# Loading each stage's first data in the stage before it, and three reorderings, in a hybrid RWKV-7 and differential-attention layer

## The chip, the core and the metric

The kernel runs on one NeuronCore of a Trainium2 chip. TensorE (PE) multiplies matrices into PSUM, VectorE (DVE) and ScalarE (ACT) work elementwise and read PSUM, GpSimd (POOL) works elementwise on SBUF, and SyncE (SP) issues nearly all DMAs. The metric is the device time of one execution in microseconds (us); lower is better. All data are float32.

## The reference, cut to what matters

Two sequences of 512 and 2048 tokens go through one layer, each by itself. The kernel lays them one after the other: 2560 tokens, 20 chunks of 128.

```python
u = rmsnorm(h, norm_pre);  proj = u @ w_in
c = centred_conv(proj[..., :o0], conv_w, conv_b)           # 3 taps
y_rw = rwkv7_mixer(c, ...) * silu(proj[..., o0:o1])        # 8 heads, both directions
y_da = diff_attention_mixer(q, k, v, ...) * silu(proj[..., o4:])
h = h + concat([y_rw, y_da]) @ w_out
e = rmsnorm(p @ ple_proj, ple_norm)
return h + sigmoid(h @ ple_gate_w + ple_gate_b) * e

# diff_attention_mixer: 4 heads, two score maps (m = 0, 1) each
s = q_m @ k_m.T - slope[head] * |qpos - kpos|
att = softmax(s[m=0]) - lam * softmax(s[m=1]);  o = att @ v
lam = exp(sum(lv[0]*lv[1])) - exp(sum(lv[2]*lv[3])) + lam_init
```

## The kernel before

Seven stages run one after the other. Each is a `Phase`, at whose end all engines meet at a barrier (L44). Within a stage every engine has its own instruction stream, in the order in which the program writes it; semaphores tie the streams together. DMAs are issued by SP in the order of its stream, except in the chain stage, where ACT issues some.

- **conv** (0 to 671 us): norm, transposes, the first projection, the taps and the packs for the recurrence. At its end SP stores packs and 64x64 "corner" blocks `ab` for each of 20 columns; ACT fills the one buffer `ab` only when the stores of the column before have landed (L374 to L379).
- **rest** (671 to 1415 us): 20 tiles `t` of 128 tokens. PE makes five products of 512 columns each (u = 0, 1: q and k; 2: v; 3, 4: the two gates) into four PSUM banks `tm` in turn, 16 matmul instructions each, and then transposes q and k of tile t-1. ACT evicts u = 0 to 2 and takes tanh(x/2) of 3 and 4. DVE makes the gate, (tanh + 1) * x, from the tanh in SBUF and x in the PSUM bank (`gate`, L896), so PE may reuse a gate's bank only after DVE. Beside that DVE inverts the 64x64 triangular blocks of the recurrence (`solve`, L856): pairs of TensorTensor instructions, L873 (product of a column and a row into `tmp`) and L875 (add into `tt`). All operands of both lie in SBUF. The solve is cut in 54 pieces, three per tile, so it is spread over tiles 0 to 17. When the last block is done, ACT copies it turned (L830) before it evicts tile 18. POOL only clears buffers.
- **unit** (1415 to 2191 us): 80 units (4 head pairs, 20 chunks), software-pipelined by one. On PE, body `n` is scores(n+1, d=0), transposes, joined(n), scores(n+1, d=1), applied(n), inner(n+1), outputs(n). Scores go to two banks `sc`, which `masked` on DVE (L1125) multiplies by a mask into SBUF; scores of d = 1 reuse the banks, and inner needs both masks. DVE's body is masked(n+1, 0), two copies of joined (L1142), masked(n+1, 1), products(n+1), and then for h = 0, 1 the sums of outputs(n) (L1154, L1157).
- **chain** (2191 to 2256 us): 20 sequential steps over chunks; SP loads carries, ACT loads and stores `ysum`.
- **short attention** (2256 to 2334 us): 512 tokens, 4 query blocks of 4 heads, 16 steps in one line; below h counts them through. **Long attention** (2334 to 3026 us): 2048 tokens, 16 blocks of 4 heads. Each starts by loading the identity, the lambda rows, q, K and V, and makes its distance table `wide` (iota on POOL, L1468; one DVE instruction, L1523) and lambda on DVE and ACT.
- **output** (3026 to 3743 us): 20 tiles: transposes of y, mixing on DVE, product with w_out, the embedding branch, the gate product. It starts by loading rows, w_out and the first tiles; L1857 are its transposes, L1863 its products.

One step of the attention, with the streams in their order:

- PE body h: tb(h), the transposes of the combined attention (L1607), after DVE's combine(h); PV(h) (L1615), after ACT evicted tb(h); scores(h+3) (L1592), into the two banks `at_g`, after DVE's reduce(h+2) has read them.
- DVE body h: combine(h) (reciprocal, factor, L1559), after ACT's second exp of h; reduce(h+2) (L1544 for each map, then the negated maxima L1549), after scores(h+2).
- ACT body h: evict tb(h) (L1502), exp(h+1, second map), exp(h+2, first map) (L1486), then the output o(h) from PV(h) (L1511).

Short attention has NB = 1 block of 512 columns in a row of scores, long attention NB = 4.

Of the kernel before, what the change touches and what calls it, by code (L numbers as in the profile page):

```python
# [18 lines left out]
P = 128  # L19
# [79 lines left out]
def conv_phase(nc, w, x_pair, tokens, sequences, x_d, norm_pre, w_in, ident_d, uT_d, packs, ablk, w_up, a_up, vectors, table, full):  # L99
# [10 lines left out]
    with Phase(nc, "cv") as ph:  # L110
# [41 lines left out]
            "pk_stored", "ab_stored", "step")}  # L152
        block = ph.ctx.enter_context(nc.Block())
# [34 lines left out]
        def _(sp):  # L188
# [35 lines left out]
            def store_corners(k):  # L224
                b, g = k // G, k % G
                sp.wait_ge(s["am_evac"], 2 * k + 2)
                for d in range(2):
                    for h in range(2):
                        sp.dma_start(ab_v[g][d][h][b], ab[:, d, h, :, :]).then_inc(s["ab_stored"], 16)
# [67 lines left out]
        def _(act):  # L297
# [77 lines left out]
            def corner(k, h):  # L375
                act.wait_ge(s["am_ready"], k + 1)
                if k:
                    act.wait_ge(s["ab_stored"], 64 * k)
                nc.scalar.copy(ab[:, :, h, :, :], am[h][:, :].rearrange("p (d q t) -> p d q t", d=2, q=NQ)).then_inc(s["am_evac"], 1)  # L379
# [312 lines left out]
def rest_phase(nc, w_in_place, first_u, tokens, uT_d, w_in, q_gain, k_gain, ident_d, q_kT, v_tok, gates, ablk, tblk, nblk):  # L692
# [7 lines left out]
    with Phase(nc, "rs") as ph:  # L700
# [6 lines left out]
        gains = ph.sb("gains", [P, 5])  # L707
        ident = ph.sb("ident", [P, P])
# [7 lines left out]
            "w2", "w3", "w4", "const", "gains_ready", "u_in0", "u_in1", "tm_ready", "tm_act", "tm_dve", "qk_sq", "qk_sum", "qk_mean", "qk_root",  # L716
# [24 lines left out]
        def _(sp):  # L741
# [10 lines left out]
            def store_tok(t):  # L752
                sp.wait_ge(s["tm_act"], 5 * t + 3)
                sp.dma_start(v_v[t], tok_out[t % 2][:, 0, :]).then_inc(s[f"tok_stored{t % 2}"], 16)
                sp.wait_ge(s["tm_dve"], 2 * t + 2)
# [44 lines left out]
        def _(pool):  # L800
            for j in range(NJ):
# [4 lines left out]
                nc.gpsimd.memset(tt[j % 2][:, :, :].rearrange("p s t -> p (s t)")[:, ::B + 1], 1.0).then_inc(s["cleared"], 1)  # L806

        @block.scalar
        def _(act):
# [14 lines left out]
            for t in range(NT + 2):  # L824
# [8 lines left out]
                for u in range(5):  # L833
# [15 lines left out]
                    else:  # L849
                        nc.scalar.activation(tok_out[t % 2][:, u - 2, :], tm[n % 4][:, :], ACT.Tanh, scale=0.5).then_inc(s["tm_act"], 1)  # L850
# [3 lines left out]
        def _(dve):  # L854
# [41 lines left out]
            def gate(t, u):  # L896
                n = 5 * t + u
                dve.wait_ge(s["tm_act"], n + 1)
                nc.vector.scalar_tensor_tensor(tok_out[t % 2][:, u - 2, :], tok_out[t % 2][:, u - 2, :], 1.0, tm[n % 4][:, :],  # L899
                                               ALU.add, ALU.mult).then_inc(s["tm_dve"], 1)  # L900

# [3 lines left out]
            for t in range(NT):  # L905
                if t:
                    gate(t - 1, 4)
# [5 lines left out]
                gate(t, 3)  # L913
            gate(NT - 1, 4)
# [3 lines left out]
        def _(pe):  # L918
# [9 lines left out]
            pe.wait_ge(s["const"], 96)  # L928
            for t in range(NT):
# [3 lines left out]
                for u in range(5):  # L933
# [4 lines left out]
                    if n >= 4:  # L938
                        if (n - 4) % 5 < 3:
                            pe.wait_ge(s["tm_act"], n - 3)  # L940
                        else:
                            pe.wait_ge(s["tm_dve"], 2 * ((n - 4) // 5) + (n - 4) % 5 - 2)
                    for k in range(KC):
                        last = nc.tensor.matmul(tm[n % 4][:, :], uT[b % 2][:, k, half], w[:, k, at:at + 512], start=(k == 0), stop=(k == KC - 1))  # L944
                    last.then_inc(s["tm_ready"], 1)
                if t:
# [4 lines left out]
def unit_phase(nc, tokens, packs, tblk, nblk, carry, local, kept, ident_d, full):  # L951
# [5 lines left out]
    with Phase(nc, "un") as ph:  # L957
# [159 lines left out]
        def _(dve):  # L1117
# [17 lines left out]
            def body(n, j, par, more):  # L1135
                m, jm, pm = nxt(n, j, par)
                if more:
                    masked(m, pm, 0)
# [11 lines left out]
                for h in range(2):  # L1150
# [6 lines left out]
                    nc.vector.tensor_tensor(local_out[par][ys, 0, :], ob[h][ys, 192:192 + P], local_out[par][ys, 0, :], ALU.add).then_inc(s["sum_evac"], 1)  # L1157

# [3 lines left out]
            products(0, 0)  # L1162
            chunks(dve, body)
# [117 lines left out]
def chain_phase(nc, tokens, sequences, carry, local, kept, y):  # L1281
# [4 lines left out]
    with Phase(nc, "ch") as ph:  # L1286
# [5 lines left out]
        s = {n: ph.sem(n) for n in ("carry0", "carry1", "carry2", "carry3", "h_ready", "h_evac", "y_ready", "y_evac", "stored")}  # L1292
# [40 lines left out]
        def _(dve):  # L1333
            for i, first, t, chunk, last in steps:
# [14 lines left out]
                for d in range(2):  # L1349
                    c = chunk[d]  # L1350
                    dve.wait_ge(loaded[c], 16)
                    nc.vector.tensor_tensor(ysum[:, c, :], yb[2 * (t % 2) + d][:, :], ysum[:, c, :], ALU.add).then_inc(s["y_evac"], 1)

# [19 lines left out]
def attention_phase(nc, name, first, count, q_kT, v_tok, o_tok, lam_d, ident_d):  # L1373
# [9 lines left out]
    with Phase(nc, name) as ph:  # L1383
        kT = ph.sb("kT", [P, HD, S])
# [593 lines left out]
```

## Time and profile before

| What | us |
|---|---|
| Three runs | 3749.05, 3742.22, 3749.46 (median 3749.05) |
| Profiled execution | 3744.75, its span 3743.0 |
| PE busy | 3479.2 (93%), granted clock 0.975 in the mean |
| DVE busy | 2335.3 (62%) |
| ACT busy | 1409.3 (38%) |
| POOL busy | 382.0 (10%) |

PEclk is TensorE's granted clock: 1.00 is 2.4 GHz, 0.50 is 1.2 GHz. A duration behind a start time is that of one instruction, or, with xN, from the start of the first of N to the end of the last. What stands in brackets is how long the engine sat idle before it, and what it waited for. A share of busy time is an average over seven stages with different bounds, so each stage has to be read by itself.

### The profile page before, as it was taken

To read this page: it belongs to the slowest core of one execution; us is meant where nothing else is said; L and a number is where in the kernel's file an instruction comes from. 1 tells how busy PE (TensorE), PEld (TensorE's weight loads), DVE (VectorE), ACT (ScalarE), POOL (GpSimd) and SP (SyncE) were. 2 spreads that over 40 slices of the span, in tenths; PEclk is the share of its full clock that TensorE was granted. 3 is DMA by queue.
4 is the path that set the end of the run, shared out by engine and by line. 5 is a ranking of instruction groups with operands and counts; after the bars stand their busy time and mean duration, and the time that the engine had idled before them with its cause. 6 is when DMAs were issued, how large, how long until landed. Compare 5 with 4: busy or idle time off the path is not lost. (4 is left out here: it accounts for less than half of the span.)

```text
span 3743.0 us, 56377 instructions
## 1 busy us (share of the span) xinstructions
PE 3479.2 (93%) x21081; PEld 2281.9 (61%) x21081; DVE 2335.3 (62%) x4283; ACT 1409.3 (38%) x2572; POOL 382.0 (10%) x679
## 2 busy tenths in 40 slices
PE   7999998799999997999999986899999959999998
PEld 5788886344444446777777773566777634444444
DVE  3555555799999944566665655777777734444443
ACT  3445444132332322222222204566666622323322
POOL 0343333000000002222222200000000000000000
PEclk9999999899999998999999998999999979999999
DMA  4353435522222224433333352300000041222121
GB/s 145 134 163 116 138 120 174 184 73 102 100 101 92 84 87 131 132 116 106 107 107 107 107 164 79 96 11 14 11 14 11 12 185 54 80 80 80 59 74 44
DMA packets 307944, 355.04 MB, mean 95 GB/s; under 512 B 122380, under 2 KB 234712, under 8 KB 305312
## 3 DMA queue, kind: packets, MB, share of 16 engines
q1 hardware_dynamic: 294304, 341.82, 27.8%
q10 hardware_dynamic: 13440, 10.49, 0.9%
q8 instruction: 133, 2.18, 0.2%
q14 instruction: 67, 0.55, 0.1%
HBM read 194.95 MB, written 157.29 MB: 94 GB/s over the span
## 5 line engine op out<-in xcount | busy, mean ns | idle before, releaser
L595 PE MATMUL cv_pj<-cv_uT,w 128*128 128x257 f32 (+1 forms) x2240 | 503.3, 382 | 0.0
L595 PEld LDWEIGHTS cv_pj<-cv_uT,w 128*128 128x128 f32 (+1 forms) x2240 | 410.4, 186 | 89.1 <-issue 21.8
L1592 PE MATMUL at_g<-at_kT,at_qz 64*128 64x512 f32 x1088 | 303.6, 634 | 30.8 <-DMA at_kT<-scratch_q_kT 25.5
L875 DVE TENSOR_TENSOR rs_tt<-rs_tt,rs_tmp 128x63 f32<-128x63 f32 (+31 forms) x315 | 288.9, 917 | 10.8
L873 DVE TENSOR_TENSOR rs_tmp<-rs_tt,rs_al 128x63 f32<-128x63 f32 (+31 forms) x315 | 284.2, 902 | 15.6 <-DMA rs_al<-scratch_ablk 6.0
L1615 PEld LDWEIGHTS at_pb<-at_v,at_attT 128*128 128x128 f32 x2176 | 249.8, 192 | 64.6 <-issue 47.0
L1544 DVE CUSTOM_DVE_ANT_0 at_sca<-at_g,at_nd 128x1024 f32<-128x1024 f32 (+1 forms) x144 | 167.8, 1166 | 183.5 <-PE at_g L1592 183.0
L1863 PE MATMUL fn_gb<-fn_wg,fn_hT 128*128 128x512 f32 x640 | 278.0, 592 | 1.7 <-ACT fn_hT L1722 1.7
L1863 PE MATMUL fn_hb<-fn_wo,fn_mixT 128*128 128x512 f32 x640 | 279.4, 594 | 0.3 <-ACT fn_mixT L1722 0.3
L1615 PE MATMUL at_pb<-at_v,at_attT 128*128 128x128 f32 x2176 | 265.1, 279 | 13.0 <-ACT at_attT L1502 13.0
L944 PE MATMUL rs_tm<-w,x_pair 128*128 128x512 f32 x480 | 214.1, 604 | 32.4 <-DMA rs_gains<-in_da_k_norm_dram 19.8
L1125 DVE TENSOR_TENSOR un_su<-un_sc,un_mask 128x448 f32<-128x448 f32 x320 | 183.5, 613 | 65.5 <-PE un_sc L1184 65.5
L944 PE MATMUL rs_tm<-w,rs_uT 128*128 128x512 f32 x480 | 210.4, 597 | 4.4 <-DVE rs_tok_out L899 4.3
L1863 PEld LDWEIGHTS fn_hb<-fn_wo,fn_mixT 128*128 128x128 f32 x640 | 120.5, 191 | 144.9 <-issue 144.9
L1863 PEld LDWEIGHTS fn_gb<-fn_wg,fn_hT 128*128 128x128 f32 x640 | 120.0, 190 | 145.4 <-issue 145.4
L1592 PEld LDWEIGHTS at_g<-at_kT,at_qz 64*128 64x128 f32 x1088 | 128.2, 190 | 110.3 <-issue 85.2
L1486 ACT ACTIVATE at_sca<-at_sca,at_nm 128x2048 f32<-128x2048 f32 (+1 forms) x80 | 139.6, 1744 | 144.4 <-DVE at_nm L1549 144.4
L1502 ACT COPY at_attT<-at_tb 128x512 f32<-128x512 f32 x272 | 146.9, 588 | 111.5 <-PE at_tb L1607 111.5
L944 PEld LDWEIGHTS rs_tm<-w,x_pair 128*128 128x128 f32 x480 | 91.6, 194 | 148.3 <-issue 110.0
L1607 PEld LDWEIGHTS at_tb<-at_ident,at_sca 128*128 128x128 f32 x1088 | 115.7, 141 | 103.2 <-DVE at_sca L1559 46.5
L1607 PE MATMUL at_tb<-at_ident,at_sca 128*128 128x128 f32 x1088 | 154.5, 284 | 23.3 <-ACT at_attT L1502 17.3
L1544 DVE CUSTOM_DVE_ANT_0 at_scb<-at_g,at_nd 128x1024 f32<-128x1024 f32 (+1 forms) x144 | 167.1, 1161 | 0.0
(256 smaller groups left out, 5773.7 us busy)
## 6 DMA issues: line engine op xcount, KB each, us to landing
un_pk<-scratch_packs SPq DMA_DIRECT2D x80, 640.0 KB, 3.9
scratch_packs<-cv_pk SPq DMA_DIRECT2D x19, 2048.0 KB, 6.7
w<-in_w_in_dram SPq DMA_DIRECT2D x6, 2048.0 KB, 12.0
x_pair<-in_x_dram SPq DMA_DIRECT2D x20, 512.0 KB, 3.6
scratch_uT<-cv_uT SPq DMA_DIRECT2D x5, 2048.0 KB, 7.9
scratch_ablk<-cv_ab SPq DMA_DIRECT2D x80, 128.0 KB, 3.6
rs_al<-scratch_ablk SPq DMA_DIRECT2D x5, 2048.0 KB, 8.9
scratch_gate<-rs_tok_out SPq DMA_DIRECT2D x40, 256.0 KB, 2.4
```

The lines of the kernel that those rows point to most:

```text
L595: last = nc.tensor.matmul(pj[n % 3][0:r, 0:HALF], w[:, c, m * P:m * P + r], uT[b % 2][:, c, HALF * hf:HALF * hf + HALF], start=(c == 0), s ...
L873: st.step(nc.vector.tensor_tensor(part, column, row, ALU.mult))
L875: last = nc.vector.tensor_tensor(target, target, part, ALU.add)
L944: last = nc.tensor.matmul(tm[n % 4][:, :], uT[b % 2][:, k, half], w[:, k, at:at + 512], start=(k == 0), stop=(k == KC - 1))
L1125: nc.vector.tensor_tensor(su[par][:, d, h, :], sc[h][:, 0:448], mask[:, d, :], ALU.mult).then_inc(s["sc_evac"], 1)
L1486: nc.scalar.activation(t[:, :], t[:, :], ACT.Exp, bias=nm[:, h % 2, m:m + 1], accum_out=rs[:, h % 2, m:m + 1]).then_inc(s["exp_done"], 1)
L1502: nc.scalar.copy(attT[h % 2][:, 4 * k:4 * k + 4, :].rearrange("p c q -> p (c q)"), tb[(k if NB > 1 else h) % 2][:, :]).then_inc(s["tp_evac ...
L1544: nc.vector.tensor_tensor_reduce(out=scores_of(h, m)[:, k * W:(k + 1) * W], in0=gb[m][:, :], in1=nd[par][:, k * W:(k + 1) * W], scale=SLOP ...
L1592: last = nc.tensor.matmul(gb[m][:, c * 512:(c + 1) * 512], qz[par][rows, h, :], kT[rows, h, at:at + 512], start=True, stop=True)
L1607: last = nc.tensor.transpose(tb[(k if NB > 1 else h) % 2][:, c * P:(c + 1) * P], sc0[h][:, (4 * k + c) * P:(4 * k + c + 1) * P], ident[:, :])
L1615: last = nc.tensor.matmul(pb[h % 2][:, 0:P], attT[h % 2][:, c, :], v[:, c, h * P:(h + 1) * P], start=(c == 0), stop=(c == count - 1))
L1863: last = nc.tensor.matmul(banks[i][:, :], lhsT[:, k, :], w[:, k, i * HALF:(i + 1) * HALF], start=(k == 0), stop=(k == kc - 1))
```

## The change

Eight edits:

1. **conv.** The last column's corners go to a spare buffer (`ab_last`, in a window no longer used), so ACT need not wait for the stores of the column before.
2. **rest, gates.** ACT copies the gate's bank to SBUF (`raw`) after its tanh, and that copy frees the bank. POOL makes the gate from the two, in two TensorTensor instructions. DVE makes no gates.
3. **rest, start.** PE waits for the constants (identity and gains) only before its first transposes, not at the start.
4. **unit.** masked(n+2, 0) is done between the h = 0 and the h = 1 sums of unit n, not at the start of body n+1.
5. **chain and attention, ahead.** The tiles q0, K, V and `wide` of the short attention are allocated before the chain stage, loaded at the end of its SP stream and made on POOL and DVE in it; the chain ends when they have landed. In the same way the short attention issues the loads of the long one (8.25 MB) at the start of its SP stream, ahead of its own q for block 1. The identity is loaded once.
6. **attention, lambda.** Its instructions come after the first two reductions, not first.
7. **short attention, skew.** On PE tb(h+1) comes in body h, ahead of PV(h).
8. **output.** The long attention's SP stream ends with the loads of y, o, bonus, gates and rows for output tile 0, and waits for them. The output stage loads w_out in two halves with tile 1 between them, and mixes tile 1 right after tile 0, with y(1) transposed between the halves of the first product.

```diff
@@ conv
+        ab_last = win[NK % 2][:, 0:2, 0:512].rearrange("p d (h q t) -> p d h q t", h=2, q=NQ)
-                if k:
+                if k and k < NK - 1:
                     act.wait_ge(s["ab_stored"], 64 * k)
@@ rest, gpsimd
+            def gate(t, u):
+                pool.wait_ge(s["tm_act"], 5 * t + u + 1)
+                out = tok_out[t % 2][:, u - 2, :]
+                nc.gpsimd.tensor_tensor(out, out, raw[:, u - 3, :], ALU.mult).then_inc(s["gate_step"], 1)
+                pool.wait_ge(s["gate_step"], 2 * t + u - 2)
+                nc.gpsimd.tensor_tensor(out, out, raw[:, u - 3, :], ALU.add).then_inc(s["gated"], 1)
+            clear(0)
+            clear(1)
+            for t in range(NT):
+                for u in (3, 4):
+                    gate(t, u)
+                if t - 1 in finished and finished[t - 1] + 2 < NJ:
+                    clear(finished[t - 1] + 2)
@@ rest, scalar
-                        nc.scalar.activation(tok_out[...], tm[n % 4][:, :], ACT.Tanh, scale=0.5).then_inc(s["tm_act"], 1)
+                        nc.scalar.activation(tok_out[...], tm[n % 4][:, :], ACT.Tanh, scale=0.5)
+                        if t:
+                            act.wait_ge(s["gated"], 2 * t + u - 4)
+                        nc.scalar.copy(raw[:, u - 3, :], tm[n % 4][:, :]).then_inc(s["tm_act"], 1)
@@ rest, tensor
-            pe.wait_ge(s["const"], 96)
...
+                        pe.wait_ge(s["tm_act"], n - 3)
@@ unit, vector
-                if more:
-                    masked(m, pm, 0)
                 dve.wait_ge(s["q_ready"], n + 1)
...
                     nc.vector.tensor_tensor(local_out[par][ys, 0, :], ob[h][ys, 192:192 + P], ...)
+                    if h == 0 and n + 2 < NI:
+                        masked(n + 2, par, 0)
@@ chain, sync
+            sp.dma_start(ident[:, :], ident_d).then_inc(s["ident"], 16)
+            following.load(sp)
+            sp.wait_ge(s["ident"], 16)
+            following.landed(sp)
@@ class Ahead
+    def load(self, sp):
+        sp.dma_start(self.q0[:, :, :], self.q_v[0]).then_inc(self.s["q0"], 16)
+        for h in range(DA_HEADS):
+            sp.dma_start(self.kT[:, h, :], self.k_v[:, h, :]).then_inc(self.s[f"k{h}"], 16)
+        for h in range(DA_HEADS):
+            sp.dma_start(self.v[:, :, h * P:(h + 1) * P], ...).then_inc(self.s[f"v{h}"], 16)
@@ attention, sync
+            if following:
+                following.load(sp)
             load_q(1, 1)
...
+            if output:
+                output.load(sp)
+                output.landed(sp)
+            if following:
+                following.landed(sp)
@@ attention, tensor
+            if NB == 1:
+                turned(0, 0)
             def body(n, j, par, more):
                 for h in range(HD):
+                    one, two, three = [ahead(n, j, par, h, more, d) for d in (1, 2, 3)]
+                    if NB > 1:
+                        turned(n, h)
+                    elif one:
+                        turned(one[0], one[3])
                     if two and NG > 1:
                         scores(*two, range(1, NG))
@@ output, tensor
+            for i in range(2):
+                pe.wait_ge(s[f"wo{i}"], 16)
+                for k in range(KC):
+                    last = nc.tensor.matmul(hb[i][:, :], mixT[:, k, :], wo[:, k, i * HALF:(i + 1) * HALF], ...)
+                last.then_inc(s["h_mm"], 1)
+                if i == 0:
+                    y_in(0, 1, 3, 1)
```

## Rows read from the trace of the kernel before

**Rows 1.** Two stages: length, then busy PE, PEld, DVE, ACT, POOL; clock, DMA share, GB/s.

```profile
671.30:1415.20 743.90, 714.21 (x1760) 322.28 (x1760) 652.08 (x754) 202.66 (x284) 18.56 (x11) 0.98 0.28 99
2255.90:2333.50 77.60, 51.87 (x256) 30.23 (x256) 44.88 (x149) 40.27 (x102) 0.86 (x1) 0.85 0.19 58
```

**Rows 2.** Groups of the rest stage by line: the solve and the gates.

```profile
L873 DVE TENSOR_TENSOR rs_tmp<-rs_tt,rs_al 128x63 f32<-128x63 f32 (+31 forms) x315 | 284.2, 902 | 15.6 <-DMA rs_al<-scratch_ablk 6.0
L899 DVE SCALAR_TENSOR_TENSOR rs_tok_out<-rs_tok_out,rs_tm 128x512 f32<-128x512 f32 x40 | 25.9, 684 | 31.0 <-ACT rs_tok_out L850 30.4
```

**Rows 3.** Waits of TensorE between 690 and 1345 us.

```profile
PE rs_tm L944 <- DVE rs_tok_out L899: 16.8, 9, 3.7
```

**Rows 4.** Timeline (start us, us, engine, line), conv stage: TensorTensor of 512 elements, alone and at once.

```profile
617.56 0.68 DVE L504 TENSOR_TENSOR cv_ak<-cv_kc,cv_ua 128x512 f32<-128x512 f32 x1
...
632.44 1.19 POOL L176 TENSOR_TENSOR cv_pk<-cv_ak,cv_up 128x512 f32<-128x512 f32 x1
...
651.81 1.63 POOL L176 TENSOR_TENSOR cv_uT<-cv_ak,cv_dn 128x512 f32<-128x512 f32 x1
652.32 1.67 DVE L176 TENSOR_TENSOR cv_uT<-cv_ak,cv_dn 128x512 f32<-128x512 f32 x1
```

**Rows 5.** Timeline, end of the solve in the rest stage.

```profile
1345.60 7.30 ACT L830 COPY rs_al<-rs_tt 128x4096 f32<-128x4096 f32 x1 [7.05 <-DVE rs_tt L875]
...
1352.80 1.07 ACT L839 COPY rs_qk<-rs_tm 128x512 f32<-128x512 f32 x2
...
1355.51 13.90 PE L944 MATMUL rs_tm<-rs_w_gates,rs_uT 128*128 128x512 f32 x32
```

**Rows 6.** Timeline, one unit of the unit stage.

```profile
2159.89 1.14 DVE L1125 TENSOR_TENSOR un_su<-un_sc,un_mask 128x448 f32<-128x448 f32 x2
...
2161.09 0.60 PE L1181 MATMUL un_sc<-un_pk 64*128 64x192 f32 x4 [0.36 <-DVE un_su L1125]
...
2163.36 1.10 PE L1206 MATMUL un_xq<-un_vz,un_su 128*128 128x64 f32 x8 [0.15 <-DVE un_su L1125]
```

**Rows 7.** Timeline, one head of the short attention at the full clock.

```profile
2284.30 0.75 DVE L1559 SCALAR_TENSOR_TENSOR at_sca<-at_scb,at_cf,at_sca 128x512 f32<-128x512 f32 x1
2285.30 0.66 PE L1607 MATMUL at_tb<-at_ident,at_sca 128*128 128x128 f32 x4
2285.69 0.69 DVE L1544 CUSTOM_DVE_ANT_0 at_sca<-at_g,at_nd 128x512 f32<-128x512 f32 x1 [0.63 <-PE at_g L1592]
...
2286.69 1.16 PE L1615 MATMUL at_pb<-at_v,at_attT 128*128 128x128 f32 x8 [0.73 <-ACT at_attT L1502]
...
2287.78 1.13 PE L1592 MATMUL at_g<-at_kT,at_qz 64*128 64x512 f32 x4
2287.84 0.75 DVE L1559 SCALAR_TENSOR_TENSOR at_sca<-at_scb,at_cf,at_sca 128x512 f32<-128x512 f32 x1
```

**Rows 8.** Timeline, the short attention at the half clock: its first scores, then a PV.

```profile
2262.98 2.08 PE L1592 MATMUL at_g<-at_kT,at_qz 64*128 64x512 f32 x4 [12.51 <-DMA at_kT<-scratch_q_kT]
...
2265.36 0.69 DVE L1544 CUSTOM_DVE_ANT_0 at_sca<-at_g,at_nd 128x512 f32<-128x512 f32 x1 [2.44 <-PE at_g L1592]
...
2273.76 2.08 PE L1615 MATMUL at_pb<-at_v,at_attT 128*128 128x128 f32 x8 [0.73 <-ACT at_attT L1502]
```

**Rows 9.** Stretches of the short attention with the granted clock (PEclk).

```profile
2272.00:2276.00 4.00, 3.27 (x14) 2.64 (x16) 2.45 (x9) 2.13 (x6) 0.00 (x0) 0.50 0.00 0
2280.00:2284.00 4.00, 3.27 (x22) 2.15 (x22) 2.85 (x10) 2.72 (x9) 0.00 (x0) 1.00 0.04 12
```

**Rows 10.** A stretch before the end of the chain stage: DMA share and GB/s.

```profile
2244.00:2248.00 4.00, 4.00 (x102) 3.96 (x99) 3.10 (x10) 0.00 (x0) 0.00 (x0) 1.00 0.81 297
```

**Rows 11.** Timeline, start of the long attention: its first reduction.

```profile
2346.95 1.23 DVE L1544 CUSTOM_DVE_ANT_0 at_sca<-at_g,at_nd 128x1024 f32<-128x1024 f32 x1 [2.58 <-PE at_g L1592]
```

**Rows 12.** Timeline, start of the output stage: first transposes, those of the second mix.

```profile
3035.49 1.09 PE L1857 MATMUL fn_tr<-fn_ident,fn_yb 128*128 128x128 f32 x4 [13.31 <-DMA fn_p<-in_p_dram]
...
3079.88 1.96 PE L1857 MATMUL fn_tr<-fn_ident,fn_mix 128*128 128x128 f32 x8 [10.11 <-DVE fn_mix L1803]
```

More of the change, by code:

```diff
@@ L800, in _, with clear @@
         def _(pool):
-            for j in range(NJ):
+            def clear(j):
                 if j >= 2:
@@ L1162, in _ @@
             products(0, 0)
+            masked(1, 1, 0)
             chunks(dve, body)
@@ L1383, in attention_phase @@
     with Phase(nc, name) as ph:
[L1384 to L1388 removed]
+        kT, v, wide = here.kT, here.v, here.wide
+        qz = [here.q0, ph.sb("qz1", [P, HD, P])]
         nd = [ph.sb(f"nd{i}", [P, S]) for i in range(2)]
@@ L1594, in scores, with turned @@
                                 last.then_inc(s["sc_ready"], 1)
+            def turned(n, h):
+                pe.wait_ge(s["att_done"], n * 4 + h + 1)
+                for k in range(NB):
+                    pe.wait_ge(s["tp_evac"], n * (4 * NB) + NB * h + k + 1)
+                    for c in range(4):
+                        last = nc.tensor.transpose(tb[(k if NB > 1 else h) % 2][:, c * P:(c + 1) * P], sc0[h][:, (4 * k + c) * P:(4 * k + c + 1) * P], ident[:, :])
+                    last.then_inc(s["tp_ready"], 1)
             scores(0, 0, 0, 0, range(NG))
@@ L1949, in hybrid_encoder @@
             unit_phase(nc, tokens, packs, tblk, nblk, carry, local, kept, a["ident"], full)
-            chain_phase(nc, tokens, sequences, carry, local, kept, y)
-        for i, (first, count) in enumerate(sequences):
-            attention_phase(nc, f"at{i}", first, count, q_kT, v_tok, o_tok, a["da_lambda"], a["ident"])
+            chain_phase(nc, tokens, sequences, carry, local, kept, y, ahead, ident, a["ident"])
+        rows = [a[n] for n in ("rw_ln_g", "rw_ln_b", "da_subln", "ple_norm", "ple_gate_b")]
+        output = OutputAhead(nc, ctx, y, o_tok, local, gates, rows)
+        with ExitStack() as late:
+            for i, (first, count) in enumerate(sequences):
+                here, ahead = ahead, Ahead(nc, late, f"at{i + 1}", *sequences[i + 1], q_kT, v_tok) if i + 1 < len(sequences) else None
+                attention_phase(nc, f"at{i}", first, count, q_kT, o_tok, a["da_lambda"], ident, here, ahead, None if ahead else output)
         output_phase(nc, tokens, a["x"].rearrange("(c p) d -> c p d", p=P), a["p"].rearrange("(c p) d -> c p d", p=P), y, local, gates,
                      o_tok, out.rearrange("(c p) d -> c p d", p=P), a["w_out"][0], a["ple_proj"][0], a["ple_gate_w"][0],
-                     [a[n] for n in ("rw_ln_g", "rw_ln_b", "da_subln", "ple_norm", "ple_gate_b")], a["ident"])
+                     rows, ident, output)
 def kernel(**inputs):
```

209 lines of the change are left out of this document (110 added, 99 removed).

## Prediction

> **What bounds the kernel now.** The stages follow each other over barriers, so I read the busy times of each stage first [rows 1], then the waits, then timelines at the stage changes and in one steady round of each loop that the change touches. The page's 93% for TensorE says little: it is a mean over stages with different limits.
>
> In the rest stage both engines are full: PE is busy 714 of 744 us, DVE 652, and DVE's idle time lies behind the solve. L873 (284 us; L875 is alike) is the solve, and nearly nothing precedes it but the load of its block [rows 2]. PE waits 16.8 us for gates [rows 3]. In the short attention PE is busy 52 of 78 us [rows 1]: neither engine is full, so a round trip sets the time. In the unit stage PE waits 0.36 us and 0.15 us per unit for masks [rows 6].
>
> I sum against the profiled execution, 3744.75 us. It lies 4.3 us under the median, 3749.05.
>
> **Short attention, the skew (+65 us).** This is the largest term. Now a chain runs scores(h+3), reduce(h+3), combine(h+2), tb(h+2), PV(h+2), scores(h+5): it comes round once in two steps. In numbers at the full clock [rows 7]: combine's end to tb 0.25 (2285.05 to 2285.30), tb to PV 1.39, PV to scores 1.09, scores to the reduction 1.40 (1.13 for the matmuls and about 0.27 to be seen; the half clock shows 2.08 and 2.38 [rows 8]), first reduction to the end of the next combine 2.90 (2285.69 to 2288.59). The sum is 7.03, half of it 3.52; the rows show a step of 3.54 (2284.30 to 2287.84). So this recurrence is the bound.
>
> After the change scores(h+3) stands behind tb(h+1), which waits for combine(h+1), and the next thing in DVE's stream after combine(h+1) is reduce(h+3), which waits for scores(h+3). The chain comes round in one step. The eviction is hidden (tb to PV falls from 1.39 to about 0.5, the issue of four transposes out of 0.66), but the step is 0.25 + 0.5 + 1.09 + 1.40 + 2.90 = 6.14 us at the full clock. ACT is not later: o(h) and the eviction of tb(h+1) fit while PE makes the scores. At the half clock tb takes about 0.9 and PV about 2.0 (2.08 against 1.16 [rows 8]), scores to reduction 2.38: 8.4 us. There are 16 steps, of which 13 rounds contain scores: 13 x (6.14 - 3.54) = +34, or 13 x (8.4 - 3.54) = +63, and +2 for a tail at the half clock.
>
> Which level? At 2272 to 2276 the clock was still 0.50, although PE was busy 3.27 of 4 us; at 2280 it was 1.00 with the same figure [rows 9]. At 2276 it had not yet risen, so steps as full as these carry no promise of it. After the change PE has 3 us without work in every step, from the start on. I take the half clock, +65, and keep +34 as the other end.
>
> **Rest stage, the gates (+30 us).** Removed from DVE: 36 gates within the solve's tiles at 0.684 us [rows 2], 25 us. Removed from PE: 16.8 us of waits [rows 3], and edit 3 starts PE about 4 us sooner. Added on ACT: 40 copies of about 0.6 us; ACT is busy 203 of 744 us [rows 1], hidden. Added on POOL: 80 TensorTensors of 512 elements, POOL has nothing else. What they cost is in rows 4: a DVE TensorTensor with both inputs in SBUF takes 0.68 us alone and 1.67 beside a POOL TensorTensor, which itself goes from 1.19 to 1.63. So each POOL instruction takes about 0.99 us from DVE, when DVE is at such instructions; the solve is, some 90% of the time. 72 POOL instructions lie in tiles 0 to 17: 72 x 0.99 x 0.9 = 64 us. DVE's net is +39. Of that a slack absorbs some: the last solve ends at 1345.6, ACT's copy of 7.30 ends at 1352.9, tile 18's first bank is evicted by 1353.8 with its signal, and the product that needs that bank (the second 16 of the 32 from 1355.51) starts at 1362.5 [rows 5], 8.7 later. Rest: +30. POOL's own clear() now waits in line with the gates, 35 us of a tile ahead of anybody's need. Bounds: without a collision PE becomes the bound and the stage gains 16.8 + 4 = 21; with each POOL instruction blocking for its whole 1.19 us it is 77 - 25 - 9 = +43.
>
> The Trainium skill (SBUF — State Buffer, Who interferes with whom) says that a DVE instruction with two SBUF inputs contends with a GpSimd instruction that reads SBUF, and that the loser waits for the other's whole instruction. The trace shows the contention at 0.99 us [rows 4]; by the rule in full it would be the +43 bound.
>
> **Unit stage, the masks (-14 us).** masked(n+2, 0) starts when scores are seen, about 0.8 us before its present 2159.89, and PE's wait of 0.36 goes. But the h = 1 sums, 1.08 us, now stand ahead of the copies that applied needs: they end about 3.75 us into the unit where they ended at 3.37, and applied, which started at 3.86, starts at 3.82. The second mask then ends near 4.93 instead of 5.12, and inner follows 0.17 sooner. 80 x 0.17 = 14. The ends are 80 x 0.04 = 3 and 80 x 0.36 = 29 [rows 6].
>
> **Loads ahead of the short attention (0).** Now its first reduction is 9.5 us into the stage (2265.36 [rows 8], start 2255.9). With the data there it would be 2.7 us in: -6.8. But the chain's end already moves 297 GB/s at a DMA share of 0.81 [rows 10], and 2.3 MB more at some 300 GB/s lengthen it by about 5.5; lambda's instructions before combine(0) take the last microsecond. Ends: -6 and +3. The 8.25 MB issued ahead of q of block 1 need some 27 us; block 1's first scores come about 25 us in: up to 2 us, inside the rounding.
>
> **Long attention, its start (-8).** Its first reduction stands at 2346.95 [rows 11], 13.4 us into the stage; with K, q and `wide` there it is scores at the half clock (3.8) and 0.3: 4.1. That is -9.3; lambda's instructions, now in front of combine(0), give back 1.5. DVE's table for it runs beside PE's last work of the short attention. Ends: -10 and -5.
>
> **Output (-13).** The first transposes start 9.8 us into the stage and those of the second mix at 3079.88 [rows 12]. The long attention is lengthened by loads of 1.6 MB, 7 us from issue to landing. The mixing then starts 6 us earlier in absolute time less 2, and mix 1 need not wait for the end of the first product: it starts at about 3055 instead of 3070.5. Its transposes come at about 3067: -13. If the 12 MB that follow are late, it is -5; -18 if the loads land in 3 us.
>
> **conv (-1).** Its end is full of stores; ACT's wait goes, SP's stores start 1.3 sooner at best. 0 to -1.3.
>
> **Sum.** 3744.75 + 65 + 30 - 14 + 0 - 8 - 13 - 1 = 3804 us.
>
> **Rivals.**
> - *Full clock.* The same mechanisms, but TensorE's clock holds 1.00 in the short attention, +34 for +65: 3773. For it: in the last steps before, with more idle time, the clock stayed up; against it: it is at 0.50 when the stage starts [rows 8], and the thinner steps are the new steady state.
> - *No collision, half clock.* POOL's reads don't cost the solve, -21 for +30: 3753. Against it is every pair in rows 4.
> - *Faster: PE's waits are what counted in the rest stage.* Place: DVE's solve against PE's products. If a POOL instruction takes less than about 0.5 us from DVE, the 25 us of gates that leave it outweigh that, together with the 8.7 of slack, PE is the bound and the stage gains 21; with the full clock in the attention the sum is 3744.75 - 21 + 34 - 14 - 8 - 13 - 1 = 3722.
>
> **How the numbers follow.** 3804 with 0.52, 3773 with 0.27, 3753 with 0.08, 3722 with 0.13. 0.2% is 7.5 us, about what a measurement of this kernel tells from no change. Faster takes all of the last but little else: 0.15; same, mostly the lower half of 3753's spread: 0.07; slower 0.78. The range: up by the +43 bound and the small ends of the gains, 3804 + 13 + 15 = 3832; down to 3745, which leaves out the last rival and little more. The likeliest case alone spans 3785 to 3832.
>
> **What would show it.** Short attention: L1592 to L1592 in 8.4 us (6.1 at the full clock), with DVE waiting for PE `at_g` in each step; a step near 3.5 would refute it. Rest: L873 and L875 means up from 0.90 by some 10%, their end at about 1385, POOL TensorTensors near 1.6 to 2 us; means unchanged would refute it. Unit: idle before L1181 gone, the stage near 762 us. The prediction is wrong above all if both large terms fail together.

## Result and profile after

| | us |
|---|---|
| Before, four runs | median 3745.64 (3741.64 to 3749.46) |
| Changed, four runs | median 3817.36 (3815.09 to 3819.61) |
| Ratio | 1.0192, 95% interval 1.0174 to 1.0209 |
| Predicted | 3804, range 3745 to 3832, slower with 0.78 |

The profiled execution took 3815.60 us (span 3813.9), 70.9 more than the one of before. By stage, from the stretches between barriers:

| Stage | before | after | measured | predicted |
|---|---|---|---|---|
| conv | 671.3 | 670.2 | -1.0 | -1 |
| rest | 743.9 | 786.3 | +42.4 | +30 |
| unit | 775.6 | 767.1 | -8.5 | -14 |
| chain | 65.1 | 69.8 | +4.7 | about +5.5, returned by the next stage |
| short attention | 77.7 | 131.0 | +53.3 | with chain: +65 |
| long attention | 692.2 | 693.6 | +1.4 | -8, and +7 for the output's loads |
| output | 717.3 | 696.0 | -21.4 | -20 (with those +7: -13) |

Stretches of the changed kernel (length, then busy PE, PEld, DVE, ACT, POOL; clock, DMA share, GB/s), rest stage and short attention; compare [rows 1]:

```profile
670.25:1456.55 786.30, 727.02 (x1760) 328.29 (x1760) 696.62 (x714) 217.19 (x324) 160.24 (x90) 0.96 0.27 94
2293.36:2424.32 130.96, 72.41 (x256) 47.70 (x256) 47.02 (x149) 41.44 (x102) 3.44 (x1) 0.63 0.27 82
```

DVE has 40 instructions fewer in the rest stage and is busy 45 us longer: those of its instructions that read two inputs from SBUF have become dearer (its reductions stay at 1220 ns). In the short attention DVE's and ACT's busy time hardly moved (44.88 to 47.02, 40.27 to 41.44) while the stage grew by 53 us: no work was added, the engines wait for each other. TensorE waits 46.0 us for DVE's combine, where it was 1.6, and DVE 80.8 us for the scores (11.3 of them at the stage's start), where it was 14.7. PE's busy time grew to 72.41 us with the same 256 instructions, at a granted clock of 0.63 in the mean for 0.85.

The groups of the rest stage, changed kernel; L893 and L895 were L873 and L875 [rows 2]:

```profile
L895 DVE TENSOR_TENSOR rs_tt<-rs_tt,rs_tmp 128x63 f32<-128x63 f32 (+31 forms) x315 | 322.1, 1023 | 10.8
L893 DVE TENSOR_TENSOR rs_tmp<-rs_tt,rs_al 128x63 f32<-128x63 f32 (+31 forms) x315 | 315.5, 1002 | 15.6 <-DMA rs_al<-scratch_ablk 6.0
L816 POOL TENSOR_TENSOR rs_tok_out<-rs_tok_out,rs_raw 128x512 f32<-128x512 f32 x40 | 75.1, 1878 | 3.1
L814 POOL TENSOR_TENSOR rs_tok_out<-rs_tok_out,rs_raw 128x512 f32<-128x512 f32 x40 | 67.0, 1676 | 526.7 <-ACT rs_raw L870 526.7
```

Before, the solve's two groups took 284.2 + 288.9 = 573.1 us (the second is the row below, kernel before); now 637.6:

```profile
L875 DVE TENSOR_TENSOR rs_tt<-rs_tt,rs_tmp 128x63 f32<-128x63 f32 (+31 forms) x315 | 288.9, 917 | 10.8
```

TensorE's waits in this stage, changed kernel:

```profile
PE rs_tr L936 <- DVE rs_qk L914: 29.4, 8, 7.6
PE rs_tm L951 <- ACT rs_qk L856: 24.4, 8, 6.5
```

The wait for gates [rows 3] is gone, as the change intends. In its place TensorE waits 53.8 us, three times as long: 29.4 for DVE's normalised q and k, which stand in DVE's stream behind pieces of the solve, and 24.4 for ACT, which itself stands behind DVE. DVE is the bound of this stage, and these waits are how TensorE sees it.

One step of the short attention, changed kernel; compare [rows 7]:

```profile
2343.09 0.75 DVE L1611 SCALAR_TENSOR_TENSOR at_sca<-at_scb,at_cf,at_sca 128x512 f32<-128x512 f32 x1
...
2343.90 1.12 PE L1665 MATMUL at_tb<-ident,at_sca 128*128 128x128 f32 x4 [3.05 <-DVE at_sca L1611]
2344.81 1.92 PE L1687 MATMUL at_pb<-at_v,at_attT 128*128 128x128 f32 x8
2346.65 1.23 PE L1656 MATMUL at_g<-at_kT,at_qz 64*128 64x512 f32 x4
...
2348.20 0.69 DVE L1596 CUSTOM_DVE_ANT_0 at_sca<-at_g,at_nd 128x512 f32<-128x512 f32 x1 [4.36 <-PE at_g L1656]
...
2350.13 0.75 DVE L1611 SCALAR_TENSOR_TENSOR at_sca<-at_scb,at_cf,at_sca 128x512 f32<-128x512 f32 x1
```

Read it as a circle, a chain of waits that closes on itself: DVE combines, and only then can PE turn; PE turns, multiplies PV and makes the next scores, while DVE waits 4.36 us for them; DVE reduces and combines, while PE waits 3.05. Each waits for the other once per step, and a step is 7.04 us. Over the stage:

```profile
PE at_tb L1665 <- DVE at_sca L1611: 46.0, 16, 3.1
...
DVE at_sca L1596 <- PE at_g L1656: 80.8, 15, 11.3
```

### The profile page after: what moved, and what is told of

It is laid out like the page before. It is cut to its first block and busy times, and to the rows that moved or that the text cites. A ratio compares the mean times of both kernels' runs of the same rounds, so it can differ in the third digit from the quotient of the medians.

```text
span 3813.9 us, 56468 instructions
## 1 busy us (share of the span) xinstructions
PE 3512.0 (92%) x21081; PEld 2305.7 (60%) x21081; DVE 2392.6 (63%) x4243; ACT 1425.3 (37%) x2612; POOL 523.6 (14%) x759
## 5 line engine op out<-in xcount | busy, mean ns | idle before, releaser
L597 PEld LDWEIGHTS cv_pj<-cv_uT,w 128*128 128x128 f32 (+1 forms) x2240 | 410.5, 186 | 89.1 <-issue 21.8
L1656 PE MATMUL at_g<-at_kT,at_qz 64*128 64x512 f32 x1088 | 307.6, 644 | 25.7 <-DVEq L1583 15.6
L895 DVE TENSOR_TENSOR rs_tt<-rs_tt,rs_tmp 128x63 f32<-128x63 f32 (+31 forms) x315 | 322.1, 1023 | 10.8
L893 DVE TENSOR_TENSOR rs_tmp<-rs_tt,rs_al 128x63 f32<-128x63 f32 (+31 forms) x315 | 315.5, 1002 | 15.6 <-DMA rs_al<-scratch_ablk 6.0
L1687 PEld LDWEIGHTS at_pb<-at_v,at_attT 128*128 128x128 f32 x2176 | 264.1, 201 | 50.2 <-issue 47.0
L1687 PE MATMUL at_pb<-at_v,at_attT 128*128 128x128 f32 x2176 | 277.9, 288 | 2.3 <-ACT at_attT L1569 2.3
L1933 PE MATMUL fn_hb<-fn_wo,fn_mixT 128*128 128x512 f32 x608 | 264.1, 592 | 0.0
L1665 PE MATMUL at_tb<-ident,at_sca 128*128 128x128 f32 x1088 | 162.4, 294 | 68.1 <-DVE at_sca L1611 50.2
L1665 PEld LDWEIGHTS at_tb<-ident,at_sca 128*128 128x128 f32 x1088 | 121.3, 146 | 153.6 <-DVE at_sca L1611 96.8
```

The source lines that it names most:

```text
L597: last = nc.tensor.matmul(pj[n % 3][0:r, 0:HALF], w[:, c, m * P:m * P + r], uT[b % 2][:, c, HALF * hf:HALF * hf + HALF], start=(c == 0), s ...
L893: st.step(nc.vector.tensor_tensor(part, column, row, ALU.mult))
L895: last = nc.vector.tensor_tensor(target, target, part, ALU.add)
L1656: last = nc.tensor.matmul(gb[m][:, c * 512:(c + 1) * 512], qz[par][rows, h, :], kT[rows, h, at:at + 512], start=True, stop=True)
L1665: last = nc.tensor.transpose(tb[(k if NB > 1 else h) % 2][:, c * P:(c + 1) * P], sc0[h][:, (4 * k + c) * P:(4 * k + c + 1) * P], ident[:, :])
L1687: last = nc.tensor.matmul(pb[h % 2][:, 0:P], attT[h % 2][:, c, :], v[:, c, h * P:(h + 1) * P], start=(c == 0), stop=(c == count - 1))
```

## Experiments

All times beside the kernel before on the same chip (3744.3, 3744.1 and 3744.4 us in the three groups of runs). The first three take edits back.

**1. The short attention's old order.**

```diff
-            if NB == 1:
-                turned(0, 0)
...
-                    if NB > 1:
-                        turned(n, h)
-                    elif one:
-                        turned(one[0], one[3])
+                    turned(n, h)
```

> The changed kernel with the order of the short attention's TensorE stream as before (transposes of head h, PV of h, scores of h+3); all else stays. Theory A (the order: the transposes of h+1 put the scores behind DVE's combine, so DVE waits for scores and TensorE for combine in turn): the step falls from about 7.2 us to 3.5 where no load is in the way, so 13 x 3.7 = 48 us go. But block 1 then needs its q about 14 us into the stage and it lands 30 us in, behind the 8.25 MB of the next stage, so some 13 of them come back as one wait for at_qz: the stage takes 131 - 48 + 13 = 96 us or less, the kernel about 3780. Rival B (the granted clock and the loads make the steps long, not the order): steps stay at 5 us or more after q has landed, the stage above 110 us. The rest stage stays at 786 us.

Measured: 3773.62 us, ratio 1.0076 (1.0059 to 1.0092). The short attention takes 86.6 us, the step is 3.53, and one step is 16.81 long, with TensorE waiting 11.8 us for q. Theory A holds; in the changed kernel itself the same wait was 5.81 us, since the slow steps hid the rest.

**2. DVE makes the gates again.** ACT's copies to `raw` go too.

```diff
-                nc.gpsimd.tensor_tensor(out, out, raw[:, u - 3, :], ALU.mult)...
-                nc.gpsimd.tensor_tensor(out, out, raw[:, u - 3, :], ALU.add)...
...
+                nc.vector.scalar_tensor_tensor(tok_out[...], tok_out[...], 1.0, tm[n % 4][:, :], ALU.add, ALU.mult).then_inc(s["tm_dve"], 1)
```

> The changed kernel with edit 2 undone: DVE makes the gates from the PSUM bank, no copy on ACT, POOL only clears. Theory A (POOL's 80 TensorTensors take time from DVE's two-input instructions): L873/L875's kin fall from 1.01 us to 0.91 in the mean, their sum from 638 to 573 us, and the rest stage from 786.3 to about 740 (743.9 before, less up to 4 that the earlier start of TensorE gives): kernel about 3771. Rival B (DVE's solve is longer because TensorE's or ACT's traffic changed, or the stage is longer because the gates' banks or the transposes wait in a new order): the means stay near 1.0 and the stage above 765. The short attention stays at 131 us.

Measured: 3776.74 us, ratio 1.0087 (1.0070 to 1.0104). The solve's groups are back at 902 and 917 ns, the stage at 744.0 us:

```profile
L877 DVE TENSOR_TENSOR rs_tt<-rs_tt,rs_tmp 128x63 f32<-128x63 f32 (+31 forms) x315 | 289.0, 917 | 10.8
L875 DVE TENSOR_TENSOR rs_tmp<-rs_tt,rs_al 128x63 f32<-128x63 f32 (+31 forms) x315 | 284.1, 902 | 15.6 <-DMA rs_al<-scratch_ablk 6.0
```

Theory A holds, but not the last 4 us: TensorE's first wait is 15.6 us for 19.8 (edit 3 is still in) and the stage is as long as before, since DVE is its bound.

**3. Both**, by the two diffs above.

> The changed kernel with edit 2 and edit 7 undone (DVE's gates, the old order of the short attention). The two lie in different stages, so their effects add: 3817 - 46 - 35 = about 3736, rest stage 740, short attention 96 or less. Against the kernel before only the unit masks (-8.5), the first stages' ends and starts (-1, -4), the output (-21) and the attention's loads are left: faster than before by about 10 us. If they do not add (for instance a clock that stays low from one stage into the next), it is above 3750.

Measured: 3736.76 us, ratio 0.9978 (0.9969 to 0.9988), rest 744.0, short attention 87.1. By stage the two costs add, and what is left of the change makes the kernel 7.5 us faster (about 10 were expected). Its TensorE in the short attention:

```profile
2285.57 2.08 PE L1650 MATMUL at_g<-at_kT,at_qz 64*128 64x512 f32 x4 [11.98 <-DMA at_qz<-scratch_q_kT]
```

**4. The skew kept, scores ahead of the transposes.**

```diff
+                    if NB == 1 and three:
+                        scores(*three, [0])
                     if NB > 1:
                         turned(n, h)
                     elif one:
                         turned(one[0], one[3])
...
-                    if three:
+                    if NB > 1 and three:
                         scores(*three, [0])
```

> The changed kernel, with the short attention's transposes still one head ahead of PV, but the scores of h+3 issued ahead of them (scores h+3, transposes h+1, PV h). Theory A (what costs is that the scores stand behind the transposes' wait for combine): the step falls to about 3.3 to 3.6 us, and the wait for q of block 1 appears as in the kernel without the skew: the stage takes 85 to 97 us, the kernel about 3780. Rival B (the skew itself costs: transposes ahead of PV, the clock, the two transposed banks): the step stays above 6 us and the stage near 131.

Measured: 3793.03 us, ratio 1.0126 (1.0109 to 1.0143), stage 106.3 us for the 85 to 97 expected. Steps are 4.43 to 4.44 us where the granted clock is 1.00 (4.96 once, with one more copy on ACT, of the distances), and up to 6.03 where it is lower (0.72 in that one). After the wait for q, the last step left out, the mean step is 4.92 (7.37 in the changed kernel; without the skew it settles at 3.53), so having the scores behind the transposes explains 2.5 of 3.8 us, and 1.4 stay that neither theory expected. What sets 4.44 stands in the timeline of one step:

```profile
2385.05 0.66 PE L1665 MATMUL at_tb<-ident,at_sca 128*128 128x128 f32 x4 [1.42 <-DVE at_sca L1611]
...
2385.54 1.06 PE L1689 MATMUL at_pb<-at_v,at_attT 128*128 128x128 f32 x8
...
2386.64 0.37 ACT L1578 ACTIVATE at_o<-at_pb,at_ri 128x128 f32<-128x128 f32 x1 [2.19 <-PE at_pb L1689]
2386.90 0.58 ACT L1569 COPY at_attT<-at_tb 128x512 f32<-128x512 f32 x1
2387.37 0.73 ACT L1551 ACTIVATE at_scb<-at_scb,at_nm 128x512 f32<-128x512 f32 x1
...
2388.22 0.17 DVE L1607 RECIPROCAL at_ri<-at_rs 128x2 f32<-128x2 f32 x1 [1.46 <-ACT at_scb L1551]
...
2388.68 0.75 DVE L1611 SCALAR_TENSOR_TENSOR at_sca<-at_scb,at_cf,at_sca 128x512 f32<-128x512 f32 x1
```

The bank turned at 2385.05 is ready at 2385.7, but ACT first waits for PV and copies its output (2386.64), then evicts (2386.90), then makes the exponential (2387.37) that the next combine needs. It is a second one-step circle: 0.49 + 1.10 + 0.26 + 0.47 + 0.85 + 0.46 from the transposes to the next combine, and 0.81 from that to the next transposes: 4.44.

**5. POOL writes constants in place of its two TensorTensors.**

```diff
-                nc.gpsimd.tensor_tensor(out, out, raw[:, u - 3, :], ALU.mult)...
+                nc.gpsimd.memset(out, 0.5)...
-                nc.gpsimd.tensor_tensor(out, out, raw[:, u - 3, :], ALU.add)...
+                nc.gpsimd.memset(out, 1.0)...
```

> The changed kernel with POOL's two TensorTensors per gate replaced by two memsets of the same 512 columns, which write SBUF and read nothing (the gates are left out: constants stand in their place). ACT's copies, the semaphores and every order stay. Theory A (it is POOL's reading of SBUF that holds up DVE's two-input instructions): the solve's two groups fall from 1.00 and 1.02 us in the mean to 0.91, their sum from 638 to 573 us; DVE no longer makes gates either, so the solve ends some 25 us earlier than in the kernel before and TensorE is the bound: rest stage about 723 us (743.9 less 16.8 of waits and 4 at its start), kernel 3754. Rival B (any work of POOL on SBUF, or ACT's 40 copies, does it): means stay near 1.0, the stage at 786, or in between for memsets that are shorter.

Measured, one run: 3747.29 us, rest stage 716.5:

```profile
L895 DVE TENSOR_TENSOR rs_tt<-rs_tt,rs_tmp 128x63 f32<-128x63 f32 (+31 forms) x315 | 288.8, 917 | 10.8
L893 DVE TENSOR_TENSOR rs_tmp<-rs_tt,rs_al 128x63 f32<-128x63 f32 (+31 forms) x315 | 284.2, 902 | 15.8 <-DMA rs_al<-scratch_ablk 6.2
L816 POOL MEMSET rs_tok_out<- 128x512 f32 x40 | 21.0, 525 | 2.3
```

Eighty POOL instructions on the same tiles cost the solve nothing, nor do ACT's 40 copies: its means are those of the kernel before. Theory A holds. As constants stand in place of the gates, this is a bound and not a kernel: 27 us (743.9 to 716.5) is what the edit could have brought if the gate cost DVE nothing.

**6. One POOL TensorTensor per gate**; the addition is left out, so this too is only a probe.

```diff
-                nc.gpsimd.tensor_tensor(out, out, raw[:, u - 3, :], ALU.mult).then_inc(s["gate_step"], 1)
-                pool.wait_ge(s["gate_step"], 2 * t + u - 2)
-                nc.gpsimd.tensor_tensor(out, out, raw[:, u - 3, :], ALU.add).then_inc(s["gated"], 1)
+                nc.gpsimd.tensor_tensor(out, out, raw[:, u - 3, :], ALU.mult).then_inc(s["gated"], 1)
```

> The changed kernel with one TensorTensor per gate on POOL instead of two (the addition is left out). Theory A (each POOL TensorTensor takes the same from DVE, (638 - 573) / 72 = 0.9 us of the solve): half the excess goes, the solve's sum is 605 us and the rest stage 786 - 33 = 753 us, kernel about 3784. Rival B (the cost comes from having POOL in the way at all, its semaphores or ACT's copies): stage above 770; rival C (the cost of the first instruction is hidden behind one-input work): stage below 745.

Measured, one run: 3783.33 us, rest stage 751.9 (L891 and L893 are the solve here):

```profile
L891 DVE TENSOR_TENSOR rs_tmp<-rs_tt,rs_al 128x63 f32<-128x63 f32 (+31 forms) x315 | 305.1, 969 | 15.6 <-DMA rs_al<-scratch_ablk 6.0
L893 DVE TENSOR_TENSOR rs_tt<-rs_tt,rs_tmp 128x63 f32<-128x63 f32 (+31 forms) x315 | 300.3, 953 | 10.8
```

(605.4 - 573.1) / 36 = 0.90 us for each POOL instruction beside the solve, as (637.6 - 573.1) / 72 = 0.90 in the changed kernel. The price is per instruction: the same at 36 and at 72 of them. Experiments 5 and 6 rest on one run each, but the stage moved by 70 and 34 us, against a spread of some 5 us between runs of one kernel.

**7. q of block 1 ahead of the next stage's 8.25 MB**, on top of 3.

```diff
+            load_q(1, 1)
             if following:
                 following.load(sp)
-            load_q(1, 1)
```

> Edits 2 and 7 undone as in both_undone, and the short attention's load of q for block 1 issued ahead of the 8.25 MB of the next stage, not behind. Theory A: the 12.0 us wait for at_qz goes, and with it the low clock behind it; the short attention takes 77.7 - 6.6 = 71 us in place of 87.1, and the kernel 3736.8 - 15 = about 3721. Rival B (with q there, the next to be late is V of the short attention or the stage runs at the half clock for longer): the stage stays above 78 us.

Measured: 3717.23 us, ratio 0.9929 (0.9912 to 0.9945); the short attention takes 71.5 us in steps of 3.53. One line in SP's stream was worth 15.6 us of that stage.

**8. The unit's h = 1 sums later**, on top of 7.

```diff
                 if more:
                     masked(m, pm, 1)
-                    products(m, pm)
+                if n:
+                    sums(n - 1, 1 - par, 1)
+                if more:
+                    products(m, pm, jm)
...
+                sums(n, par, 0)
+                if n + 2 < NI:
+                    masked(n + 2, par, 0)
```

> q_first, and in the unit stage the h = 1 sums of unit n go behind masked(n+1, 1) on DVE, with ACT's copy of them behind its copy of wz, so that the joined copies follow masked(n+2, 0) at once. Theory A (what took the place of the masks' wait is the h = 1 sums standing ahead of the joined copies, 0.40 us of wait of TensorE per unit): 79 x 0.4 = 32 us at most, of which about 29 show: unit stage from 768 to 740 us, kernel about 3692. Rival B (the store of unit n-1, now 3 us later, is late for the products of n+1, or ACT's late copy holds up TensorE's outputs): stage stays at 765 or grows.

Measured: 3704.63 us, ratio 0.9903 (0.9887 to 0.9920), the fastest of all. The unit stage takes 753.7 us in place of 770.2, little more than half of the gain expected. (ACT's copy of these sums moves with them; the diff shows DVE's stream.) Waits of TensorE for DVE in the unit stage, in 7 and then in 8:

```profile
PE un_wb L1237 <- DVE un_tt L1143: 33.5, 79, 1.9
...
PE un_xq L1210 <- DVE un_su L1128: 1.4, 2, 1.2
```

```profile
PE un_xq L1223 <- DVE un_su L1136: 13.2, 79, 1.2
...
PE un_sc L1198 <- DVE un_su L1136: 7.2, 14, 0.7
PE un_tr L1207 <- DVE un_local_out L1145: 6.4, 11, 1.1
```

The wait for the copies (`un_tt`) is gone; 26.8 us of others came, among them one that rival B names: DVE now waits 104 us for stores of `local_out` to land, and TensorE sometimes behind it. So TensorE's idle time in the stage falls by only 8.6 us (49.7 to 41.1). Its busy time falls by another 7.9 (720.5 to 712.6) with the same instructions, at a granted clock of 0.99 for 0.98.

**9. The skew on both streams**, on the changed kernel with DVE's gates and q first: experiment 4's order on TensorE, and on ACT

```diff
+            if NB == 1:
+                evict(0, 0)
...
+                    if NB > 1:
+                        evict(n, h)
                     one, two = ahead(n, j, par, h, more, 1), ahead(n, j, par, h, more, 2)
                     if one:
                         exp(*one, 1)
                     if two:
                         exp(*two, 0)
+                    if NB == 1 and one:
+                        evict(one[0], one[3])
```

> q_first with the skew done on both streams: TensorE's body is scores h+3, transposes h+1, PV h; ACT evicts the transposed bank of h+1 behind its two exponentials and ahead of the output of h, where in scores_first the eviction stood behind the output of the head before. Theory A (what was left in scores_first, a step of 4.44 us and more, is a second one-step loop over ACT: combine h+1, transposes h+1, PV h, output h, eviction h+1, second exponential h+2, combine h+2): the step falls to 3.6 us or less, the short attention takes 70 to 74 us and the kernel 3717 like q_first. Rival B (a step of 4.44 is set by TensorE, whose eight PV matmuls stand ahead of the next scores): the step stays at 4.4, the stage at 84 us, the kernel at 3730.

Measured: 3723.53 us, ratio 0.9947 (0.9932 to 0.9963), stage 78.4 us for the 70 to 74 expected; 13 of 15 steps are 3.95 or 4.47, the first two 4.33 and 5.21. In the short attention only ACT's order and the place of q's load differ from experiment 4, and the full-clock step fell from 4.44 to 3.95, so the circle of experiment 4 does run over ACT and not over TensorE (rival B falls). It isn't 3.6. The circle still runs over ACT, with the output of h (0.27 us of it) between the eviction and the exponential:

```profile
2300.70 0.59 ACT L1560 COPY at_attT<-at_tb 128x512 f32<-128x512 f32 x1 [1.63 <-PE at_tb L1667]
2301.24 0.37 ACT L1580 ACTIVATE at_o<-at_pb,at_ri 128x128 f32<-128x128 f32 x1
2301.51 0.71 ACT L1545 ACTIVATE at_scb<-at_scb,at_nm 128x512 f32<-128x512 f32 x1
```

No skew that was tried beats the order without one (3.53).

**10. The unit masks alone**, on the kernel before.

> The kernel before with edit 4 alone (masked(n+2, 0) between the h = 0 and h = 1 sums of unit n). Theory A (TensorE's 42 us of waits for masks go, 33 us of waits for the joined copies come in their place): the unit stage falls from 775.6 to between 767 and 770 us as in every kernel that has the edit, all other stages stay, the kernel is 6 to 9 us faster: 3744 - 7 = 3737. Rival B (the unit stage's gain in the changed kernel comes from somewhere else, for instance from the stage's start): no change.

Measured over five rounds: 3736.84 us, ratio 0.9982 (0.9973 to 0.9992); the unit stage takes 767.7 us, all others are within 1 us of before.

## Why the prediction held, term by term

The profiled execution grew by 70.9 us for 59 predicted. By term the misses are -7 in the chain and short attention, +12.4 in the rest stage, +5.5 in the unit and +1 in the last two stages. Both large mechanisms, the one-step circle and the collision of POOL with DVE, came as worked out. The sizes are closer than the working deserves, since some misses cancel.

**Short attention and chain: +58.0 for +65.** The mechanism is shown. Its terms in the step above: combine's end to the transposes 0.06 (predicted 0.25), to PV 0.91 (0.9), to the scores 1.84 (2.0), to the reduction 1.55 (2.38), to the end of the next combine 2.68 (2.90): 7.04. The sizes for the two levels of the clock, 6.14 and 8.4, bracket it because neither level holds: in that one step the transposes and PV run at the half clock and the scores come out at 1.23 us, almost the full one. Stretches of the stage (columns as in the first fence):

```profile
2320.00:2330.00 10.00, 3.06 (x9) 1.50 (x10) 2.60 (x9) 0.81 (x2) 0.00 (x0) 0.50 0.41 103
2330.00:2340.00 10.00, 6.96 (x27) 5.08 (x28) 2.60 (x9) 2.85 (x8) 0.00 (x0) 0.67 0.00 1
2340.00:2350.00 10.00, 4.84 (x20) 2.94 (x16) 4.36 (x17) 4.28 (x11) 0.00 (x0) 0.83 0.14 44
2350.00:2360.00 10.00, 6.02 (x26) 4.97 (x27) 3.44 (x11) 2.86 (x8) 0.00 (x0) 0.69 0.03 8
2360.00:2370.00 10.00, 6.86 (x24) 3.93 (x22) 2.69 (x9) 3.68 (x10) 0.00 (x0) 0.50 0.01 3
```

The choice between "half" and "full" was a false one: the mean step is 7.37 us, and 13 x (7.37 - 3.54) = 50, for 63 predicted. Beside it the stage starts 6.6 us sooner (first reduction 2.9 us in, where it was 9.5), 6.8 predicted, and the chain is 4.7 longer, about 5.5 predicted. That 5.5 doesn't follow from the prediction's own figures: 2.3 MB at 300 GB/s are 7.7 us. Lambda's instructions ahead of the first combine cost 1.4, the tail behind the last one 2.3. What the prediction put "inside the rounding" is this row:

```profile
2323.89 2.08 PE L1656 MATMUL at_g<-at_kT,at_qz 64*128 64x512 f32 x4 [5.81 <-DMA at_qz<-scratch_q_kT]
```

q of block 1 was issued 22.3 us into the stage (2315.65), since SP took 19 us to issue the four loads of V ahead of it, and landed 30 us in; the estimate had 27 against a need at 25, and the need came at 24.7. The cost was 5.8 for "up to 2". That +58 lies so near +65 is in part luck: the circle gave 13 us less than was taken, and the late q put some of it back. That the prediction also counted ACT as "not later" was hidden by the larger circle; experiment 4 shows it as a second bound at 4.44.

**Rest: +42.4 for +30.** The price of the collision was right: 64 us predicted for the solve, 64.5 measured. The failed parts are the smaller ones. Until the last solve DVE's busy time grows from 640.9 to 688.0, 47.1, where the net was taken as 39. Only 34 gates (21.8 us) lay before that point, not 25 us of them, and the normalisation, a TensorTensor too, grew by 2.9; about 1.5 us are not assigned. Of these 47.1 the slack gave back 4.7, not 8.7. The first part of the slack was there (the second gate product of tile 18 starts 7.7 us after the solve's end, where it was 16.9), but the end lost some again:

```profile
1399.34 9.84 PE L951 MATMUL rs_tm<-rs_w_gates,rs_uT 128*128 128x512 f32 x16 [6.47 <-ACT rs_qk L856]
...
1449.32 1.97 PE L936 MATMUL rs_tr<-rs_ident,rs_qk 128*128 128x128 f32 x8 [4.05 <-DVE rs_qk L914]
```

After its wait TensorE works at a granted clock of 0.72 in the mean (16 products in 9.84 us, for 7.03 at the full one), and the last transposes wait 4.05 us for a normalisation that itself takes 1.91 us beside POOL's last gate, for 1.22.

The solve is slowed by POOL's TensorTensors and not by memsets of the same tiles (experiments 2, 5, 6). The Trainium skill (SBUF — State Buffer, Who interferes with whom) says both: a DVE instruction with two SBUF inputs contends with a GpSimd instruction that reads SBUF, and not with one that only writes it. In size the measurement decides: DVE gives 0.90 us for each, less than the whole POOL instruction (1.19 alone [rows 4], 1.68 and 1.88 here); the +43 worked out "by the rule in full" came out nearly right for other reasons: it took 77 us for the solve, which lost 64.5, and more of gates and slack against it than there was.

**Unit: -8.5 for -14** (-7.9 alone, experiment 10; in the ten profiles with the edit as it stands in the change the stage takes 767.1 to 770.4 us, a gain of 5 to 8.5). The waits for masks, 42.4 us, went as predicted (1.2 left), and 33.2 us of waits for the copies came. The step that failed is "applied, which started at 3.86, starts at 3.82":

```profile
2195.40 0.45 PE L1232 MATMUL un_xq<-un_tt,un_xf 64*64 64x64 f32 x8
2195.56 0.76 DVE L1161 SCALAR_TENSOR_TENSOR kept<-un_ob,un_fp,un_ad 64x192 f32<-64x192 f32 x2
...
2196.35 0.28 DVE L1164 TENSOR_TENSOR un_local_out<-un_ob,un_local_out 64x128 f32<-64x128 f32 x1
...
2196.56 0.60 DVE L1149 COPY un_tt<-un_xq 64x128 f32<-64x128 f32 x2
...
2197.21 1.16 PE L1243 MATMUL un_wb<-un_ax,un_tt 128*128 128x128 f32 x8 [0.40 <-DVE un_tt L1149]
```

The unit's first scores are at 2193.31, so the copies end 3.85 in (3.75 worked out) and applied starts 3.90 in. The second mask, behind the copies, ends at 5.04 for 4.93, and inner follows 0.09 sooner, not 0.17: 80 x 0.08 = 6 is about what is missing. In experiment 8, where the h = 1 sums stand behind the copies, the wait for the copies is gone: those sums are what stands in the way.

**Long attention and output: -20.0 for -21.** The first reduction comes 4.8 us into the stage where it was 13.5 (4.1 predicted). From the last store's issue to the stage's end it is 8.6 us more (7 predicted). The output's second mix is turned 33.5 us into its stage, where it was 54.3:

```profile
3151.44 1.09 PE L1927 MATMUL fn_tr<-ident,fn_mix 128*128 128x128 f32 x8 [3.02 <-DVE fn_mix L1874]
```

**conv: 0.** The twelve profiles give 669.5 to 672.0 us for the stage with the spare buffer (ten) and 671.3 and 670.9 without: edit 1 is worth nothing that can be seen. Edit 3 is worth nothing either while DVE bounds its stage (experiment 2: 744.0 with it, 743.9 before).

Of the rivals, "faster" fell on its condition: a POOL instruction had to take under 0.5 us from DVE and took 0.90. Experiment 5 shows that without it the stage gains 27 us, 6 more than the 21 that it was given. TensorE is busy 707.1 of the 716.5 us there, 7.1 less than before with the same instructions, at a granted clock of 0.99 for 0.98: that is about those 6.

Not settled: what of the rest stage's 27 us could be had with real gates. No other way of making them was tried. Nor was a POOL instruction with one input tried, so that reading SBUF and having two inputs are not told apart.

## What to carry to other kernels

When an in-order stream is skewed (one piece of work moved ahead by a step), go round every circle again and count how many steps it spans: a prefetch of one product that waits for another engine, put ahead of work that the same engine will wait for, turns a two-step circle into a one-step one, and nothing in the busy times warns of it. Moving elementwise work to an idle engine is only free where the two do not meet in memory; look for one pair of rows where both run at once, and multiply its excess by the number of instructions. Loads issued ahead for the next stage go behind the last small load of this one.

## What the runs showed of the hardware

- A POOL TensorTensor of 128x512 in SBUF costs a stream of two-input DVE instructions 0.90 us each, at 36 and at 72 of them; a POOL memset of the same size (0.525 us) costs it nothing.
- TensorE's clock need not settle: in steps of 7 us with 3 us without work it moved between 1.2 and 2.4 GHz within a step (0.50 from 2343.9 to 2346.6 us, 1.00 from 2347.3, 0.50 again from 2350.9), 0.63 in the mean over the stage.
- SP took 19.1 us to issue four loads of 1 MB behind six others; a load of 256 KB behind those came 30 us into the stage.
